# Value pages on 64 partitions with two tokens each, in a two-layer hybrid decoder step

### What is the reference?

```python
def sparse_attend(q, kg, vg, valid):
    s = jnp.einsum('bqhd,bqkhd->bqhk', q, kg).astype(jnp.float32) * (HEAD_DIM ** -0.5)
    s = jnp.where(valid[:, :, None, :], s, -jnp.inf)
    p = jax.nn.softmax(s, axis=-1).astype(vg.dtype)
    return jnp.einsum('bqhk,bqkhd->bqhd', p, vg)   # 4 heads of 64: a token's values are 256 floats
```

### What was edited?

A value page (128 tokens of 256 floats) is laid on 64 partitions, two tokens of 2 KB in all on each. Two pages of one sequence share a slot's columns, one on each half of the partitions. Items are worked in pairs: for even tokens, then for odd ones, each of four sequences contracts its two pages at once, over 128 partitions. The turns take every second column of two pages, so that `sct` matches. A pair waits for both of its items and frees both at its end.

```diff
@@ pages_of
-    return [(2 * r + grp % 2, grp // 2) for r in range(4)]
+    return [(2 * (2 * (grp % 2) + r) + grp // 2 % 2, 2 * (grp // 4) + n) for r in range(2) for n in range(2)]
@@ load_kv
-                    sync.dma_start(kv[:, s, r * 256:(r + 1) * 256],
-                                   a["kk" if item < KVV0 else "vv"][bass.ds(page + layer * N_POOL, 1)].rearrange("o p n -> (o p) n")
+                    if item < KVV0:
+                        place, pool_ = kv[:, s, r * KREC:(r + 1) * KREC], a["kk"]
+                    else:
+                        place, pool_ = kv[half(r % 2), s, r // 2 * 2 * KREC:(r // 2 + 1) * 2 * KREC], a["vv"]
+                    sync.dma_start(place, pool_[bass.ds(page + layer * N_POOL, 1)].rearrange("o p n -> (o p) n")
                                    ).then_inc(S[f"kv_in{s}"], 16)
@@ next_kv
-                        used = item + 1 - item // 8 if item < KVV0 else item + 1 - 4
+                        used = item + 1 - item // 8 if item < KVV0 else NGRP - 4 + (item - KVV0) // 2 + 1
@@ the tensor engine
-                def value_group(grp):
-
-                    item = KVV0 + grp
-                    slot = item % NKV
-                    if grp % 8 == 0:
-                        pe.wait_ge(drained(f"pt{grp // 8}"), nth(L, f"pt{grp // 8}"))
-                    pe.wait_ge(S[f"kv_in{slot}"], nth(L, f"kv_in{slot}", kv_count(item)))
-                    for r, (b, j) in enumerate(pages_of(item)):
-
-                        rows = slice(32 * (b // 2), 32 * (b // 2) + 32)
-                        ins = mm(bank_of("so")[rows, (b % 2) * 256:(b % 2 + 1) * 256], sct[:, j, rows],
-                                 kv[:, slot, r * 256:(r + 1) * 256], start=False)
-                    if grp < NGRP - 1:
+                def value_pair(pair):
+
+                    if pair % 4 == 0:
+                        pe.wait_ge(drained(f"pt{pair // 4}"), nth(L, f"pt{pair // 4}"))
+                    for item in (KVV0 + 2 * pair, KVV0 + 2 * pair + 1):
+                        pe.wait_ge(S[f"kv_in{item % NKV}"], nth(L, f"kv_in{item % NKV}", kv_count(item)))
+                    side = pair % 2 * 256
+                    for odd in range(2):
+                        for r in range(4):
+
+                            rows, slot = slice(32 * r, 32 * r + 32), (2 * pair + r // 2) % NKV
+                            o = r % 2 * 2 * KREC + odd * KREC
+                            ins = mm(bank_of("so")[rows, side:side + 256], sct[:, 2 * (pair // 2) + odd, rows],
+                                     kv[:, slot, o:o + KREC], start=False)
+                    if pair < NPAIR - 1:
                         ins.then_inc(S["kv_used"], 1)
                     else:
                         ins.then_inc(filled("so"), 1)
@@ the turns of the probabilities
-                        j = 4 * jg + r
-                        ins = turn(out[:, r * P:(r + 1) * P], srow[:, j * P:(j + 1) * P], P)
+                        o = (4 * jg + r // 2 * 2) * P
+                        ins = turn(out[:, r * P:(r + 1) * P], srow[:, o + r % 2:o + 2 * P:2], P)
@@ sixteen places like this one
-                value_group(0)
-                value_group(1)
+                value_pair(0)
@@ laid_out, on the host
-    vv = kvc[:, :, :, 1].reshape(DEPTH * N_POOL, P, 256)
+    vv = kvc[:, :, :, 1].reshape(DEPTH * N_POOL, P // 2, 512)
```

More of the change, by code:

```diff
@@ L235 @@
     "dec_ready": 1, "xws_ready": 1, "ea_ready": 6, "lin": 6, "lexp": 6, "g_ready": 6, "yh_used": 3,
-    "y_ready": 3, "ysq": 3, "mix_b": 1, "pz_ready": 1, "hfin_ready": 1, "xwb_ready": 8, "kv_used": 59, "dil_used": 14,
+    "y_ready": 3, "ysq": 3, "mix_b": 1, "pz_ready": 1, "hfin_ready": 1, "xwb_ready": 8, "kv_used": NGRP - 4 + NPAIR - 1, "dil_used": 14,
     "feat_out": 80, "state_in": 16, "tail_out": 16, "p_out": 16, "s_out": 16, "copied": 16 * 48, "key3_in": 16 * NPG, **{f"keys_in{n}": 8 * NPG for n in range(4, NB)},
@@ L1297, in _ @@
                 proj(LATE + 4)
-                value_group(2)
-                value_group(3)
+                value_pair(1)
                 prompt_turn(1)
                 proj(LATE + 5)
-                value_group(4)
-                value_group(5)
+                value_pair(2)
                 prompt_values(1)
@@ L1308, in _ @@
                 proj(LATE + 6)
-                value_group(6)
-                value_group(7)
+                value_pair(3)
                 window_values(0)
@@ L1320, in _ @@
                 proj(LATE + 7)
-                value_group(8)
-                value_group(9)
+                value_pair(4)
                 dilated_values(0)
@@ L1327, in _ @@
                 proj(LATE + 8)
-                value_group(10)
-                value_group(11)
+                value_pair(5)
                 window_values(2)
@@ L1333, in _ @@
                 proj(LATE + 9)
-                value_group(12)
-                value_group(13)
+                value_pair(6)
                 window_values(3)
@@ L1343, in _ @@
                 proj(LATE + 10)
-                value_group(14)
-                value_group(15)
+                value_pair(7)
                 window_values(4)
@@ L1374, in _ @@
                 bc(1)
-                value_group(16)
-                value_group(17)
+                value_pair(8)
                 window_values(5)
@@ L1381, in _ @@
                 for h in range(6):
-                    value_group(18 + 2 * h)
-                    value_group(19 + 2 * h)
+                    value_pair(9 + h)
                     if h < 2:
@@ L1403, in _ @@
                         bc(h + 2)
-                value_group(30)
-                value_group(31)
+                value_pair(15)
                 pe.wait_ge(drained("do"), nth(L, "do"))
```

### Where does the old version spend its time?

One profiled execution on the slowest core, in us unless ns is written; L12 is line 12 of the kernel. 1 busy time (PEld: TensorE's weight loads), 2 busy tenths in 40 slices (PEclk: granted clock), 3 DMA queues, 4 the chain that ended last, 5 costly groups with the idle time before them and its releaser, 6 DMA issues.

```text
span 793.8 us, 13238 instructions
## 1 busy us (share of the span) xinstructions
PE 678.6 (85%) x4362; PEld 457.2 (58%) x4362; DVE 386.9 (49%) x1222; ACT 163.0 (21%) x399; POOL 139.8 (18%) x198
## 2 busy tenths in 40 slices
PE   6317989999988997996759999998988899889992
PEld 4215656665665765565536766665646566655771
DVE  3025247877585523246023825888648552314623
ACT  3000211111234433120000021111204443312100
POOL 6730100000220005006720100000012000500100
PEclk9668999999999999579858999999999999957997
DMA  9237798899998788786545779898999678877333
GB/s 311 74 105 226 250 322 248 286 314 360 313 407 294 236 262 289 233 246 176 155 147 200 252 256 314 263 307 311 312 373 330 216 234 270 276 260 209 140 142 139
DMA packets 102967, 199.63 MB, mean 251 GB/s; under 512 B 14721, under 2 KB 88626, under 8 KB 95346
## 3 DMA queue, kind: packets, MB, share of 16 engines
q1 hardware_dynamic: 93938, 142.68, 54.5%
q0 software_dynamic: 6400, 55.04, 19.5%
q10 hardware_dynamic: 2560, 1.05, 0.5%
HBM read 190.56 MB, written 52.00 MB: 306 GB/s over the span
## 4 chain that ended last, share of the span: by engine, by line
PE 58%; DVE 10%; SPq 9%; DMA 9%; issue 6%; another core or an unknown queue 5%; ACT 2%; DVEq 0%; POOLq 0%
PE bank L919 55%; DMA w<-in_w 5%; SPq L450 4%; SPq L443 4%; PE bank L969 2%; DMA dil<-in_dil 2%; DVE hit L1549 1%; DMA kv<-in_kk 1%; DMA kv<-in_vv 1%; SPq L420 1%; DVE cacc L1528 1%; DMA pages<-in_pages 1%; DVE pt L1650 1%; DVE st L1655 1%
## 5 line engine op out<-in xcount | busy, mean ns | idle before, releaser
L919 PE MATMUL bank<-xn,w 128*128 128x288 f32 x1248 | 339.8, 423 | 36.4 <-DVE xn L1741 16.0
L919 PEld LDWEIGHTS bank<-xn,w 128*128 128x128 f32 x1248 | 236.9, 196 | 112.3 <-issue 44.5
L582 POOL DMA_DIRECT2D out_keep<-in_buf x64 | 32.4, 507 | 494.5 <-PE bank L919 432.4
L685 ACT ACTIVATE pt<-bank 128x288 f32<-128x288 f32 x50 | 20.5, 410 | 266.5 <-PE bank L919 266.4
L919 PE MATMUL bank<-kv,qz 128*32 128x512 f32 x256 | 62.7, 611 | 3.3 <-DMA kv<-in_kk 3.3
L919 PE MATMUL bank<-pt,w 128*128 128x288 f32 x160 | 48.6, 457 | 8.5 <-issue 5.4
L919 PE MATMUL bank<-kv,sct 128*32 128x256 f32 x512 | 42.6, 451 | 6.6 <-DMA kv<-in_vv 6.5
L1549 DVE TENSOR_SCALAR_CACHE_REDUCE hit<-sc,tb 128x516 bf16<-128x516 f32 x62 | 46.5, 750 | 2.2
L919 PEld LDWEIGHTS bank<-pt,w 128*128 128x128 f32 x160 | 33.1, 213 | 21.5 <-issue 9.2
L919 PE MATMUL bank<-dil,qcz 128*16 128x128 f32 (+1 forms) x768 | 38.7, 292 | 4.4 <-DMA dil<-in_dil 4.4
L919 PEld LDWEIGHTS bank<-dil,qcz 128*16 128x16 f32 (+1 forms) x768 | 24.4, 103 | 20.2 <-issue 10.5
(11 more groups left out here) (252 smaller groups left out, 808.0 us busy)
## 6 DMA issues: line engine op xcount, KB each, us to landing
w<-in_w SPq DMA_DIRECT2D x44, 1024.0 KB
kv<-in_kk SPq DMA_DIRECT2D x256, 128.0 KB, 4.2
kv<-in_vv SPq DMA_DIRECT2D x256, 128.0 KB, 3.9
out_keep<-in_buf POOLq DMA_DIRECT2D x64, 511.0 KB
dil<-in_dil SPq DMA_DIRECT2D x32, 576.0 KB, 6.5
out_keep<-in_buf POOLq DMA_DIRECT2D x16, 508.0 KB
kv<-in_ki SPq DMA_DIRECT2D x96, 32.0 KB, 2.7
state<-in_ssd SPq DMA_DIRECT2D x2, 1536.0 KB, 16.8
```

The costliest lines, as they stand in the source:

```text
L582: pool.dma_start(a["keep2"][ly, b, part * step:(part + 1) * step], a["buf2"][ly, b, 4 * 256 + part * step:4 * 256 + (part + 1) * step]).th ...
L685: act.activation(ptile(i), src[:, 0:T], fn).then_inc(use, 1)
L919: return pe.matmul(out, lhsT, rhs, start=start, stop=stop, skip_group_check=True, **k)
```

### How fast was the old version?

| | |
|---|---|
| median of three runs | 795.61 us (794.89 to 812.02) |
| profiled execution: its own time / span | 795.61 us / 793.8 us |
| granted TensorE clock, mean | 0.909 |
| PE busy | 678.6 us (85%) |
| DVE, ACT, POOL busy | 49%, 21%, 18% |
| value page matmuls (`bank<-kv,sct`) | 512, 42.6 us busy, 6.6 us idle before them |
| value page loads (`kv<-in_vv`) | 256 of 128 KB, 3.9 us from issue to landing |
| DMA packets | 102,967, 199.63 MB |

### Did it help?

The kernel now needs 1.8% more time.

| | before | changed |
|---|---|---|
| median of 12 runs each | 798.29 us | 813.39 us |
| ratio, with its 95% interval | | 1.018 [1.012, 1.024] |
| profiled execution: its own time / span | 795.61 / 793.8 us | 820.88 / 819.1 us |

The changed kernel is slower by 1.8%. The ratio compares the faster runs of either kernel, and the profiled execution of the changed one is among its slower runs. Of the 25.3 us between the two spans, 8.4 us lie ahead of the first load of a value page (issued at 207.0 us before, at 215.4 us after), where both programs are the same. So stretches are compared by length here, not by their place.

A forecast was written before the change was run, and what follows sets the result against it. The prediction took TensorE to bound most of the stretch, with value page and window record loads at a few points. It summed 795.6 - 4.6 + 1 + 1 = 793 us, leaned lower for the clock to 792, range 779 to 798.

The forecast's parts named there:

- Packets of 2 KB make a page a fifth cheaper: Value page loads: 64 packets of 2 KB for 128 of 1 KB, 0.34 us a page for 0.42, 21 us of transfer over 256 pages.
- Only what lies in the waits of the chain counts: Record and value page waits in the chain, 23.0 us: only a fifth of these, 4.6 us, is gained from cheaper transfers.
- The same work on TensorE; the turns with every second float cost 1 us at most: Value work on TensorE: same 512 matmuls and as many transposes; 32 transposes reading every second float add at most 1 us.
- The joint release costs about 1 us: Slot hand-over: both slots come free together, first refill about half a microsecond later, felt at few loads; 1 us lost.
- The waits and the clock: TensorE clock after the record waits, 0.65 and 0.68: shorter waits might keep it up, saving about 17 us, to 775 us.
- the one chance in eight: Chance of 1 in 8 that shorter waits keep TensorE's clock up, shrinking (22 + 29) us by a third, about 17 us.
- The forecast slow case, 811 us: Value page refills: joint release delays 30 of them by 0.5 us each, all felt, with no transfer gain; 811 us.

### Why was the prediction wrong?

**The cause.** The kernel is slower by 1.8% (813.39 for 798.29 us) because its value pages land on 64 partitions: such a page keeps the DMA engines busy longer than one that lands on all 128, and its load takes SyncE longer to issue. With nothing but the new load put into the old kernel it took 818.9 us beside 804.1, a loss as large as the change's. That the longer transfer by itself costs about 2% is shown with paired pages. The runs that show it most plainly both fetch two pages by one load, with equal bytes and as many loads. Landing on 64 partitions, the kernel took 1.0129 [1.0059, 1.0199] of the time of the kernel before (806.4 us). Landing on 128 partitions it took 0.9907 [0.9862, 0.9952] (786.3 us), and there each load was issued 0.12 us later than it could be, so that it isn't helped by a shorter issue.

The value work loses its time between the heads of the scan, where value pages are due fast: 98.4 us in both layers for 85.5. Of these 12.9 us, 9.0 are idle TensorE and 3.9 a longer busy time at a lower granted clock (in layer 0 0.62 for 0.67, both a mix of the two levels, 1.2 and 2.4 GHz). Ahead of it, where compute sets the pace at 62.8 us with either layout, the extra DMA time (a busy share of 0.82 and 0.83 for 0.78) costs nothing. What share of the 1.8% falls to the longer issue stays open; the run that tested it with single page loads leaves it at most 1.15% (1.0065 [1.0014, 1.0115]).

**"Packets of 2 KB make a page a fifth cheaper": this step failed, twice over.** The prediction priced a packet of 1 KB at 53 ns and one of 2 KB at 85 ns, from a line through the mean packet times of two windows of the hardware queue, with 21 ns of it for each packet whatever its size. The means of such windows are mixed: one packet in nine is of 4 bytes and takes 9 ns (327 and 503 of them), and packets of 1 KB took 54.6 ns in one window and 49.6 ns in the other. The trace's own packets by size gave the answer before the run: median 46 ns at 1 KB, 178 at 4.5 KB and 309 at 8 KB, which is 8 ns a packet and 38 ns a KB. By that a 2 KB packet costs 84 ns where two of 1 KB cost 92, a gain of a tenth at best; landing on 128 partitions, packets of 2 KB measured just this median of 84 ns. Then the change of partitions took more than it gave: 94 ns median and 118 ns mean, against 104 ns mean for two packets of 1 KB. At these means each of the 16 engines spent 121.1 us on the packets of all value pages for 106.7 us before, 14.4 us more, where the prediction had 21 us less.

The prediction took the packets' length as the only thing that changed and didn't ask where they land. The Trainium skill, page "SBUF — State Buffer", section "Door 1: The DMA port swizzle", says that DMA bandwidth depends on how many of the 16 ports the partitions reach, and its table puts partitions 0 to 63 on the eight even ports and 64 to 127 on the odd ones. By that rule a load of one page can use half of them. The runs with two pages a load agree in direction: landing on 64 partitions took 6.0 us for 4.5 us on 128, and the DMA engines were busy 0.87 and 0.90 ahead of the heads for 0.74 and 0.75. They don't show the full factor of two, and why it is less here stays open.

**"Only what lies in the waits of the chain counts": this failed too.** The forecast took 4.6 us off 23.0 us of waits for records and value pages in the chain that ended last. After the change these waits were 22.5 us in all, almost the same, while the kernel lost 15 us. TensorE's own idle time between the heads grew by 9.0 us (from 11.0 to 20.0), and its lower clock cost 3.9 us more; the four pieces of the chain show neither.

**"The same work on TensorE; the turns with every second float cost 1 us at most": right.** The turns of the probabilities took a median of 281 ns for 273, and the value matmuls took 379 ns in both kernels. The 62.8 us of the value work ahead of the heads are unchanged to a tenth.

**"The joint release costs about 1 us": right in that it costs next to nothing.** With only the waits and the release of two items joined, the kernel took 802.0 us, 0.9948 [0.9891, 1.0005] of before.

**Not foreseen: the issue on SyncE.** A page load onto 64 partitions takes 0.469 us to issue for 0.333. The profile before had this in its loads of index keys (`kv<-in_ki`), which also go to 64 partitions and took 469 ns. Made longer by 0.12 us a page in the old kernel, the issue moved the time by 1.0065 [1.0014, 1.0115], while an unchanged copy of the program measured 1.0058. With half as many loads, landing on 128 partitions, it moved nothing that can be seen (0.9907 for 0.9892). So it isn't the main cause between the two kernels with paired pages. With single page loads its share stays open: the longer issue alone stretched the work between the heads to 95.8 us in its profiled execution, where the unchanged copy had 87.7 and the changed kernel 98.4.

**The waits and the clock.** That a few load waits and the low clock behind them mark the sensitive place was right. That shorter waits would keep the clock up, worth some 17 us, is not what the runs show. The stretch between the heads, both layers, split into busy and idle time of TensorE:

| kernel | length us | busy us | idle us |
|---|---|---|---|
| before | 85.5 | 74.5 | 11.0 |
| unchanged copy of it | 87.7 | 75.1 | 12.6 |
| hand-over of two items joined | 86.9 | 69.7 | 17.2 |
| issue 0.12 us longer | 95.8 | 81.8 | 14.0 |
| new load alone | 101.2 | 79.7 | 21.6 |
| changed | 98.4 | 78.5 | 20.0 |
| two pages a load, on 64 partitions | 94.9 | 77.3 | 17.7 |
| two pages a load, on 128 | 79.4 | 66.5 | 12.9 |
| the same, issue 0.12 us longer | 75.8 | 60.1 | 15.7 |

The matmuls are the same in all, so the busy time follows the granted clock. Where pages land on 64 partitions the idle time is highest. But the fastest kernel idles more than the kernel before and gains by its clock alone (0.90 and 0.77 for 0.67 and 0.72). So the clock can give back about what the one chance in eight had put on it, 14.5 us of busy time, but it wasn't the changed kernel that got it, and less waiting wasn't what brought it. What kept the clock up there no run isolates.

The forecast slow case, 811 us, came near the measured time by luck: its reason, the joint release, cost next to nothing. The range, 779 to 798 us, was too narrow on the high side, as it had no term by which a transfer could become slower.

### What carries over to other kernels?

Ask of a new load two things: how long its packets are, and which partitions they reach; from 1 KB on, the second weighs more here. Price packets by size from the trace's single packets, not from the means of windows. Look for a stretch whose length compute sets in both kernels: its DMA share then compares two layouts directly, before any time is lost, if the difference is larger than that between runs of one layout (0.75 to 0.78 here). And don't take the waits in the chain, or the idle time ahead of one group of matmuls, for the time that a change can win or lose.

### What did the runs show of the hardware?

- A load from HBM onto 64 partitions is slower per byte than onto 128: packets of 2 KB 118.3 ns for 98.7 on average, and of 4 KB 259.4 ns. Loads of other tiles in the same queue suffer too: the 4.5 KB packets of the window records, on 128 partitions, went from 208.8 to 224.6 ns.
- SyncE issued a load of pages or index keys onto 64 partitions in 469 ns (rows of 512 B, 2 KB and 4 KB) and a load of pages onto 128 in 333 ns (rows of 1 KB and 2 KB). Whether the number of partitions makes it, or the change from one half to the other, no run isolates. The window record's load issued behind a load onto 64 partitions took 577 ns, behind one onto 128 partitions 422 ns.
- In layer 0 between the heads, with pages landing on 128 partitions in pairs, 305 matmuls were 28.6 us busy at a granted clock of 0.90; with pages landing on 64 the same were 41.3 us busy at 0.61. TensorE idled 6.4 and 6.6 us, so of the 12.9 us between the two all but 0.2 are busy time, at the lower clock.
- Two copies of one program differed by 1.0058 [1.0012, 1.0103] on one chip.
